# Keys projected once, their exchanged half taken from PSUM by two half-lane products, and the scan placed anew

### What does this kernel compute?

```python
def _rotary(x, pos):
    half = x.shape[-1] // 2
    ...
    x1, x2 = x[..., :half], x[..., half:]
    return jnp.concatenate([x1 * cos - x2 * sin, x1 * sin + x2 * cos], axis=-1)

h = _rms_norm(x, norm_mix[i])
proj = h @ w_in[i]
q, k, v, g, u = jnp.split(proj, [...], axis=-1)
ret = _retention(q, k, v, g, ret_gn_gain[i])     # 4 heads of 128; q and k go through _rotary
ssm = _s5(u, ...)                                # complex diagonal scan, both directions
x = x + jnp.concatenate([ret, ssm], axis=-1) @ w_out[i]
h = _rms_norm(x, norm_ffn[i])
x = x + _conv_ffn(h, w_up[i], conv_w[i], conv_b[i], w_down[i])
```

### Which lines change?

The key is projected once, not twice, into 64 slots' worth of groups instead of 80 (SLOTS); in a key's slot VectorE makes the COS product from all 128 lanes and the SINS product from two times 64 lanes, reading the other half of the PSUM bank, and GpSimd subtracts. The exchanged key columns leave the weight. The scan's operations are spread anew over the slots. The last normalised quarter of a head (`on`, b4 = 3) is made in slot 2 of the next head, and its gating in slot 3. Cut to its core:

```diff
-SCAN_AT = {0: [1] * 20, 1: [2] * 4 + [0] * 16, 2: [0] * 5 + [1] * 15, 3: [2] * 4 + [1] * 5 + [0] * 11, 4: [0] * 20}
+SCAN_AT = {0: [2] * 4 + [1] * 8 + [0] * 8, 1: [4, 0] + [1] * 8 + [0] * 10, 2: [0] * 8 + [1] * 2 + [1, 2] * 4 + [1] * 2,
+           3: [4, 0, 2, 2, 1, 1, 1, 1] + [0] * 12, 4: [0] * 20}
 ACROSS_AT = {0: [0] * 20, 1: [0] * 5 + [3] * 15, 2: [3] * 5 + [0] * 15, 3: [0] * 20, 4: [0] * 20}
...
+        SLOTS = (0, 1, 2, 3, 4, 6, 8, 10, 12, 13, 14, 15, 16, 17, 18, 19)
+        def bank_of(h, n):
+            return (h * len(SLOTS) + SLOTS.index(n)) % 4
...
-                    if hh > 0 and (n in (14, 16, 18, 19)):
-                        b4 = (14, 16, 18, 19).index(n)
...
+                    if hh > 0 and n in (14, 16, 18):
+                        pool_gate(gpsimd, s, hh - 1, (n - 14) // 2)
+                    if (hh > 1 and n == 3) or (hh == 4 and n == 19):
+                        pool_gate(gpsimd, s, hh - 2 if n == 3 else 3, 3)
...
-            gpsimd.wait_ge(*v_r[s, h, n])
+            gpsimd.wait_ge(*v_r[s, h, n - 1 if which else n])
...
-            gpsimd.tensor_tensor(out=dst[:, tsl], in0=r1[rr], in1=r2[rr], op=ALU.add).then_inc(*g_rot(s, h, which, ui))
+            gpsimd.tensor_tensor(out=dst[:, tsl], in0=r1[rr], in1=r2[rr], op=ALU.subtract if which else ALU.add).then_inc(*g_rot(s, h, which, ui))
...
         def dve_rot(vector, s, h, n):
...
+            if n < 12:
+                vector.tensor_tensor(out=r1[ui % 2], in0=bank, in1=COS[:, tsl], op=ALU.mult)
+                vector.tensor_tensor(out=r2[ui % 2][H0, :], in0=bank[H1, :], in1=SINS[H1, tsl], op=ALU.mult)
+                vector.tensor_tensor(out=r2[ui % 2][H1, :], in0=bank[H0, :], in1=SINS[H0, tsl], op=ALU.mult).then_inc(*v_r(s, h, n))
+            else:
+                dst, table = (r1, COS) if n % 2 == 0 else (r2, SINS)
+                vector.tensor_tensor(out=dst[ui % 2], in0=bank, in1=table[:, tsl], op=ALU.mult).then_inc(*v_r(s, h, n))
...
         def dve_ret(vector, s, h, n):
...
+            if n == 2 and h > 0:
+                dve_on(vector, s, h - 1, 3)
...
-            if n in (13, 15, 17, 19):
...
+            if n in (13, 15, 17) or (n == 19 and h == 3):
+                dve_on(vector, s, h, (n - 13) // 2)
...
         def pe_group(tensor, s, h, n):
-            m = h * 20 + n - 4
+            m = h * len(SLOTS) + SLOTS.index(n) - 4
...
-                    w = wq[1 if n < 12 else 0][:, kt, part * 128:(part + 1) * 128]
...
+                    w = wk[:, kt, :] if n < 12 else wq[:, kt, part * 128:(part + 1) * 128]
...
-    w_in_a = np.ascontiguousarray(np.concatenate([inter(q), inter(k), g, v, u], axis=1))
+    w_in_a = np.ascontiguousarray(np.concatenate([inter(q), k, g, v, u], axis=1))
```

More of the change, by code:

```diff
@@ L25 @@
 SIN_SCALE = 6.283185
-WIN_COLS = 3584
+WIN_COLS = 3072
 WIN = 410
@@ L263, in emit @@
         M.top = MBASE + 120 * 1024
-        wq = [M.alloc(4096, BF16, "p (k n) -> p k n", k=8) for _ in range(2)]
+        wq = M.alloc(4096, BF16, "p (k n) -> p k n", k=8)
+        wk = M.alloc(2048, BF16, "p (k n) -> p k n", k=8)
+        M.top += 2048
         wg = M.alloc(2048, BF16, "p (k n) -> p k n", k=8)
@@ L322, in emit @@
         l_ws, p_sum, a_Sx, v_Sx = [sig("l_ws%d" % i, 16) for i in range(2)], sig("p_sum"), sig("a_Sx"), sig("v_Sx")
-        l_wq, l_wg = [sig("l_wq0", 16), sig("l_wq1", 16)], sig("l_wg", 16)
+        l_wq, l_wk, l_wg = sig("l_wq", 16), sig("l_wk", 16), sig("l_wg", 16)
         p_grp, a_gs, v_r, g_rot, g_qf, g_qb = sig("p_grp"), sig("a_gs"), sig("v_r"), sig("g_rot"), sig("g_qf"), sig("g_qb")
@@ L341, in emit, with unit_q, unit_k @@
         a_ss3, g_rs3, v_yo, st_y = sig("a_ss3"), sig("g_rs3"), sig("v_yo"), [sig("st_y%d" % i, 16) for i in range(2)]
-        UNIT_V, UNIT_U = 20480, 24576
-        def unit_q(which, h):
-            return (which * 4 + h) * 2048
+        UNIT_V, UNIT_U = 16384, 20480
+        def unit_q(h):
+            return h * 2048
+        def unit_k(h):
+            return 8192 + h * 1024
         def unit_g(h):
-            return 16384 + h * 1024
+            return 12288 + h * 1024
         def wI_unit(off, ncols):
@@ L441, in load_head @@
                 if h > 0:
-                    sync.wait_ge(*p_grp[s, h - 1, 11])
-                sync.dma_start(out=wq[1], in_=wI_unit(unit_q(1, h), 256)).then_inc(*l_wq[1](s, h))
+                    sync.wait_ge(*p_grp[s, h - 1, 10])
+                sync.dma_start(out=wk, in_=wI_unit(unit_k(h), 128)).then_inc(*l_wk(s, h))
             else:
@@ L446, in load_head @@
                     sync.wait_ge(*p_grp[s, h - 1, 19])
-                sync.dma_start(out=wq[0], in_=wI_unit(unit_q(0, h), 256)).then_inc(*l_wq[0](s, h))
+                sync.dma_start(out=wq, in_=wI_unit(unit_q(h), 256)).then_inc(*l_wq(s, h))
         def sp_heads(sync, s):
@@ L552, in pool_program @@
             gpsimd.iota(out=nidx, pattern=[[1, 256]], base=0, channel_multiplier=0, allow_small_or_imprecise_dtypes=True).then_inc(*c_pool("nidx"))
-            gpsimd.dma_start(out=wI_unit(UNIT_V, 512), in_=w_in_cols(2560, 512)).then_inc(*cv_v(0))
-            gpsimd.dma_start(out=wI_unit(UNIT_U, 512), in_=w_in_cols(3072, 512)).then_inc(*cv_u(0))
+            gpsimd.dma_start(out=wI_unit(UNIT_V, 512), in_=w_in_cols(2048, 512)).then_inc(*cv_v(0))
+            gpsimd.dma_start(out=wI_unit(UNIT_U, 512), in_=w_in_cols(2560, 512)).then_inc(*cv_u(0))
             for h in range(4):
-                gpsimd.dma_start(out=wI_unit(unit_g(h), 128), in_=w_in_cols(2048 + h * 128, 128)).then_inc(*cv_h[h](0))
-                gpsimd.dma_start(out=wI_unit(unit_q(1, h), 256), in_=w_in_cols(1024 + h * 256, 256)).then_inc(*cv_h[h](1))
-                gpsimd.dma_start(out=wI_unit(unit_q(0, h), 256), in_=w_in_cols(h * 256, 256)).then_inc(*cv_h[h](2))
+                gpsimd.dma_start(out=wI_unit(unit_g(h), 128), in_=w_in_cols(1536 + h * 128, 128)).then_inc(*cv_h[h](0))
+                gpsimd.dma_start(out=wI_unit(unit_k(h), 128), in_=w_in_cols(1024 + h * 128, 128)).then_inc(*cv_h[h](1))
+                gpsimd.dma_start(out=wI_unit(unit_q(h), 256), in_=w_in_cols(h * 256, 256)).then_inc(*cv_h[h](2))
             gpsimd.wait_ge(*c_dve["pw"])
@@ L614, in pool_heads, with pool_gate @@
                         across += 1
-                    if hh > 0 and (n in (14, 16, 18, 19)):
-                        b4 = (14, 16, 18, 19).index(n)
[L617 to L620, removed]
+                    if hh > 0 and n in (14, 16, 18):
+                        pool_gate(gpsimd, s, hh - 1, (n - 14) // 2)
+                    if (hh > 1 and n == 3) or (hh == 4 and n == 19):
+                        pool_gate(gpsimd, s, hh - 2 if n == 3 else 3, 3)
+        def pool_gate(gpsimd, s, h, b4):
+            gpsimd.wait_ge(*v_on[s, h, b4])
+            gpsimd.wait_ge(*a_gs[s, h, b4])
+            dst = mixT[:, h, b4 * 512:(b4 + 1) * 512]
+            gpsimd.tensor_tensor(out=dst, in0=on[b4 % 2], in1=dst, op=ALU.mult).then_inc(*g_mixr(s, h, b4))
         def pool_across(gpsimd, s, m, o):
@@ L783, in act_heads @@
                         scalar.wait_ge(*p_grp[s, hh, n])
-                        scalar.activation(out=mixT[:, hh, n * 512:(n + 1) * 512], in_=pbf((hh * 20 + n) % 4), func=AF.Silu).then_inc(*a_gs(s, hh, n))
+                        scalar.activation(out=mixT[:, hh, n * 512:(n + 1) * 512], in_=pbf(bank_of(hh, n)), func=AF.Silu).then_inc(*a_gs(s, hh, n))
                     if hh > 0:
@@ L1154, in dve_heads @@
                 for n in range(20):
-                    if hh < 4 and n >= 4:
+                    if hh < 4 and n >= 4 and n in SLOTS:
                         dve_rot(vector, s, hh, n)
@@ L1165, in dve_rot @@
         def dve_rot(vector, s, h, n):
-            tb, part = divmod((n - 4) % 8, 2)
             ui = (n - 4) // 2
-            dst, table = (r1, COS) if part == 0 else (r2, SINS)
+            tsl = slice(ui % 4 * 512, (ui % 4 + 1) * 512)
+            bank = pbf(bank_of(h, n))
             vector.wait_ge(*p_grp[s, h, n])
[L1170 to L1174, removed]
+            if n % 2 == 0:
+                if ui >= 2:
+                    vector.wait_ge(*g_rot[s, h, 1 - (ui - 2) // 4, (ui - 2) % 4])
+                elif h > 0:
+                    vector.wait_ge(*g_rot[s, h - 1, 0, 2 + ui])
+            if n < 12:
[5 more added lines that the diff above has]
+                vector.tensor_tensor(out=dst[ui % 2], in0=bank, in1=table[:, tsl], op=ALU.mult).then_inc(*v_r(s, h, n))
         def dve_ret(vector, s, h, n):
@@ L1203, in dve_ret, with dve_on @@
                 inst.then_inc(*v_Sm(s, h, c))
-            if n in (13, 15, 17, 19):
[L1205 to L1211, removed]
+            if n in (13, 15, 17) or (n == 19 and h == 3):
+                dve_on(vector, s, h, (n - 13) // 2)
+        def dve_on(vector, s, h, b4):
+            vector.wait_ge(*a_ors[s, h, b4])
+            if b4 >= 2:
+                vector.wait_ge(*g_mixr[s, h, b4 - 2])
+            elif h > 0:
```

(17 more changed lines are left out.)

### What did one profiled run look like?

How to read it: one execution, slowest core, us unless ns; L and a number is a source line. 1 busy time by engine, 2 the same in 40 slices (tenths; PEclk the granted TensorE clock), 3 DMA queues, 4 the chain that set the end, 5 groups by cost and what they waited for, 6 DMA issues and landing times.

```text
span 2960.3 us, 45867 instructions; the slowest of 8 cores (2924.9 to 2960.3 us)
## 1 busy us (share of the span) xinstructions
PE 2586.3 (87%) x14664; PEld 1379.6 (47%) x14664; DVE 1900.5 (64%) x2800; ACT 1258.6 (43%) x2027; POOL 997.1 (34%) x1214
## 2 busy tenths in 40 slices
PE   0184987899999999988789999999988789999998
PEld 0142543444545544544454545545544454545544
DVE  7953577645747745596946856745596946847744
ACT  1243232544635524423455635524423455625533
POOL 3002187322313312147622323312147622313322
PEclk9796998987999999999999999999999999999999
DMA  9348588857223244500247323234400248333242
GB/s 107 80 101 188 100 101 102 180 171 241 86 98 103 86 142 150 167 22 26 82 162 259 139 86 114 86 142 150 168 22 26 105 155 270 115 96 103 84 157 79
DMA packets 117208, 359.11 MB, mean 121 GB/s; under 512 B 12704, under 2 KB 51232, under 8 KB 100768
## 3 DMA queue, kind: packets, MB, share of 16 engines
q1 hardware_dynamic: 77472, 320.53, 33.3%
q0 software_dynamic: 39504, 35.65, 9.6%
HBM read 321.55 MB, written 89.13 MB: 139 GB/s over the span
## 4 chain that ended last, share of the span: by engine, by line
PE 70%; DVE 11%; issue 6%; DMA 4%; POOL 4%; SPq 2%; ACT 2%; DVEq 0%; POOLq 0%; ACTq 0%
PE ph L1624 28%; PE ph L1609 15%; PE ph L1451 6%; PE ph L1584 6%; PE ph L1403 3%; DVE big L1050 2%; PE ph L1372 2%; DMA big<-wU_s 2%; PE ph L1567 1%; DMA big<-x 1%; SPq L511 1%; PE ph L1344 1%; PE ph L1421 1%; DVE big L1229 1%; PE ph L1345 1%
## 5 line engine op out<-in xcount | busy, mean ns | idle before, releaser
L1624 PE MATMUL ph<-big 128*128 128x412 bf16 (+2 forms) x5280 | 946.9, 343 | 22.3 <-DVE big L1302 11.8
L1624 PEld LDWEIGHTS ph<-big 128*128 128x128 bf16 x5280 | 521.6, 99 | 446.6 <-issue 38.6
L905 ACT ACTIVATE big<-ph,big 128x410 f32<-128x410 f32 (+1 forms) x660 | 455.1, 693 | 342.9 <-PE ph L1624 334.0
L1297 DVE SCALAR_TENSOR_TENSOR big<-ph,big 128x410 f32<-128x410 f32 (+2 forms) x660 | 420.7, 640 | 202.4 <-ACT big L905 202.1
L680 POOL TENSOR_TENSOR big<-big 128x410 bf16<-128x410 f32 (+2 forms) x330 | 323.1, 980 | 595.5 <-ACT big L887 595.5
L1451 PE MATMUL ph<-big 128*128 128x512 bf16 x1920 | 457.2, 388 | 0.3 <-DVE big L1174 0.3
L1609 PE MATMUL ph<-big 128*128 128x512 bf16 x2112 | 457.3, 379 | 0.0
L1302 DVE SCALAR_TENSOR_TENSOR big<-ph,big 128x410 f32<-128x410 f32 (+1 forms) x660 | 391.5, 635 | 0.0
L1609 PEld LDWEIGHTS ph<-big 128*128 128x128 bf16 x2112 | 206.6, 98 | 248.5
L1451 PEld LDWEIGHTS ph<-big 128*128 128x128 bf16 x1920 | 190.5, 100 | 205.0 <-issue 16.5
L589 POOL TENSOR_SCALAR big<-big 128x1 f32<-128x1 f32 x144 | 42.6, 296 | 704.5 <-ACT big L894 421.3
(11 more groups left out here) (183 smaller groups left out, 3106.4 us busy)
## 6 DMA issues: line engine op xcount, KB each, us to landing
big<-wU_s SPq DMA_DIRECT2D x99, 1024.0 KB, 5.6
big<-x SPq DMA_DIRECT2D x96, 512.0 KB, 5.2
x_s<-big SPq DMA_DIRECT2D x48, 512.0 KB, 3.4
big<-x_s SPq DMA_DIRECT2D x48, 512.0 KB, 5.1
y<-big SPq DMA_DIRECT2D x48, 512.0 KB, 3.4
big<-wD_s SPq DMA_DIRECT2D x3, 5632.0 KB, 28.3
big<-wI_s SPq DMA_DIRECT2D x24, 512.0 KB, 3.8
big<-s5sum_s SPq DMA_DIRECT2D x6, 2048.0 KB, 13.9
```

What stands on the lines that cost most here:

```text
L905: scalar.activation(out=acc[slot_of(gi, k)][vg][:, 0:b - a], in_=pbf((k % 2) * 2 + vg)[:, off:off + b - a], func=AF.Identity, scale=cw[:, ...
L1297: vector.scalar_tensor_tensor(out=A_[:, lo:n], in0=pbf((k % 2) * 2 + vg)[:, off + lo - 1:off + n - 1], scalar=cw[:, vg * NCT + c, 0:1], in ...
L1624: inst = tensor.matmul(pbf((k % 2) * 2 + vg)[:, 0:z1 - z0], lhsT=wup[n % NWU][:, kt, vg, (c % 2) * 128:(c % 2 + 1) * 128], rhs=h2T[:, kt, ...
```

### How fast was the old version?

| | us |
|---|---|
| median of 3 runs | 2939.52 |
| lowest | 2937.64 |
| profiled execution, its own time | 2961.79 |
| its span | 2960.3 |
| spans of its 8 cores | 2924.9 to 2960.3 |
| busy: TensorE matmul / VectorE / ScalarE / GpSimd | 2586.3 / 1900.5 / 1258.6 / 997.1 |

### Did it help?

The edit cost 2.2% of the run time.

The changed kernel took 3012.79 us in the median of 4 runs (lowest 3008.72); the kernel before took 2941.09 us beside it. The ratio is 1.0221 with a 95% interval of 1.0187 to 1.0255, about 65 us more. It is slower, clear of noise; whether by more than 2% the interval leaves open. The profiled execution took 3009.27 us, its span 3007.7 us; over the cores 2991.6 to 3007.7. (Now and then the cores of one die run some per cent longer at a lower clock; medians contain such runs, ratios leave them out.)

The account below looks back on a forecast made before the run. The prediction took no one engine as the limit throughout the four heads of a sequence; its terms summed to +5 to -5 us a sequence, three times, so no change: 2938 us, range 2900 to 2968.

Parts of the forecast that it names:

- TensorE's 31 us a sequence lie off the path: Four heads of a sequence: 16 projection groups removed, about 1.9 us each, 31 us of TensorE, mostly not setting the time.
- the added 11 us of VectorE can fill its 37 us of idle time: Middle sequence's 213 us: one product more for each of 16 key blocks, 11 us, could go into VectorE's 37 idle us.
- a product costs its 0.68 us: Key blocks on VectorE: a half-lane product costs what a full one does (707 ns against 683 ns).
- the chain starts some 20 us later by the placement and gets 10 back from TensorE's relief: Head 1: GpSimd's `across` chain starts some 20 us later; about 10 us return as TensorE no longer holds up rotations.
- head 0 would end 3 us sooner and the second half have 5 us less in it: Head 0 loses four scan operations, gains four products, 3 us sooner; second half has about 5 us less VectorE work.
- The strongest way to the other side: GpSimd's late start costs all 20 us in each sequence, TensorE's relief returns nothing: 3000 us; slower by over 2%: 0.08.
- the smaller conversion of the weights: At the kernel's start: a smaller weight conversion may give a few us.

### Why was the prediction wrong?

The forecast was no change, 2938 us with a range of 2900 to 2968; measured were 3012.79 us beside 2941.09, ratio 1.0221. The main cause is the product more on VectorE for each key block. With the keys projected once and nothing else changed the kernel was 1.45% slower, some 43 of the 65 us; with the two half-lane products replaced by one of 128 lanes (which leaves out the exchange of the halves), and TensorE's saving kept, only 0.38% was left. The other third is the new placement of the scan: 0.66% by itself in the kernel before, 0.8% on top of the keys, most of it VectorE's idle time behind a stretch of slots without scan operations.

*That TensorE's 31 us a sequence lie off the path: right.* In the stretch from the first key rotation to the start of GpSimd's chain of sixty `across` operations VectorE was busy 49.39 of 49.70 us before, in the one behind it 84.98 of 90.90; in between GpSimd set the pace. With 16 groups fewer a sequence and VectorE's products as many as before, the kernel got no faster (1.0038). Only the new placement brought TensorE onto the path, at the end of head 0.

*That the added 11 us of VectorE can fill its 37 us of idle time: the step that failed.* The idle time was an average over the stage. 27.5 us of it lay in the 50 us of GpSimd's chain (VectorE busy 22.47 us), where only 4 of the 16 key blocks fall. The other 12 stand in the stretches where VectorE was full, and what was added there went into the time. With the keys projected once alone, VectorE was busy 5.8 us more before the chain, which started 6.2 us later (55.9 for 49.7 from the first key rotation); from the chain's end to the last query product VectorE was busy 5.0 us more, and it took 99.8 us instead of 90.9, the rest being mostly waits at the last queries. With the end that is 15.5 us in the middle sequence and some 45 in the three.

*That a product costs its 0.68 us: too low, and it was the size of a row and not the step from one operation to the next.* The key blocks of head 0 came 1.5 us further apart (5.49 for 3.95). Three products took steps of 0.71 where two full ones took 0.60. And the order made the scan dearer: the second scan operation, now side by side with the first, where GpSimd's rotation goes in between, took 2.29 us instead of 1.69; with the last product moved behind the first scan operation, the longest there took 1.23.

The Trainium skill (SBUF — State Buffer, "Who interferes with whom") says that a VectorE instruction with two SBUF inputs contends with a GpSimd instruction that reads SBUF, by an exclusive lock, and that one with at most one SBUF input, outside the modes that use two ports, does not. The traces fit, with the keys projected once: a rotation that takes 1.27 us alone and began at 1273.42 ended at 1275.66, 1.12 us after the scan operation ahead of it (1274.54), and the scan operation behind it ended 1.08 us later (1276.74); the products, with one input in PSUM, took 0.68 or 0.69 us, beside a rotation or not. The Trainium skill (VectorE: DVE Perf Modes, "Two Vector instructions with no wait between them") has it too, as a model, that an instruction whose input or output starts in another quarter of the partitions than the last one's in the same memory starts only when every earlier one on VectorE has finished. The traces agree: behind a full-lane product of 0.68 or 0.69 us the next instruction began after 0.60, so the two overlap, and around half-lane products, each with its input or output in the other half, it began after 0.70 to 0.72, when the one ahead had ended.

*That the chain starts some 20 us later by the placement and gets 10 back from TensorE's relief: the start was near, in part by luck, and the return wasn't there.* It started 16.3 us later, but 6.2 of it by the products and 10.1 by the placement. The forecast counted eight `in` operations (those of the scan inside blocks), 12 us, as coming on top in head 1; the placement puts twelve there for eight, four more. What it left out is the hole: with no scan operation in head 0's last eight slots VectorE waited there for TensorE, and to the chain's start it stood idle for 8.3 us, where the same kernel with the old placement had it idle for 0.75. The chain then took 50.2 us for 50.0: GpSimd was busy 43.83 of those 50.00 us before, and the one wait in it that the trace lists, 0.43 us, was for its own work. There was nothing to win from TensorE, and the forecast names no row for its 10 us.

*That head 0 would end 3 us sooner and the second half have 5 us less in it: neither.* From the first key rotation, head 1's first scaled copy of the keys on VectorE came 4.5 us later (38.3 for 33.8), and from the chain's end to the last query product it took 5.3 us longer.

*The strongest way to the other side,* that GpSimd's late start costs all of its 20 us a sequence, 3000 us, was near in number, but it named the placement alone, which is a third. The later last quarter shows no gain (with the scan's old placement 1.0138 with it, 1.0145 without), nor does the smaller conversion of the weights: the first key rotation of the first sequence came at 355.8 to 361.3 us over the cores, for 353.9 to 358.0 before.

Left open: what TensorE's saving is worth with two products a block and the products apart from each other, and so whether the 0.38% that was left is the bunching alone, wasn't tried. Why the waits at head 3's last queries grew with the keys projected once stays open too.

### What carries over to other kernels?

Work moved from one engine to another is priced in the stretch in which it falls: an idle share averaged over a stage says nothing, and a cut at the marks where the limit changes hands shows which stretch would pay. Slots left without work for the engine that sets the pace are a loss too, if it then waits there for another. Work on the engine that sets the pace is priced by the step from one instruction to the next, in its new order. On VectorE, products that read PSUM lost nothing beside GpSimd's rotation here (0.68 or 0.69 us), and scan operations with both inputs in SBUF took up to 2.29 us instead of 1.22: put the first kind where GpSimd is released.

### What did the runs show of the hardware?

A product of 64 lanes took 683 to 692 ns and one of 128 lanes 684; half the lanes saved nothing, and the overlap with the next instruction was lost (steps of 0.70 to 0.72 for 0.60 us). That the changes from half to half cost the overlap, and not the 64 lanes, shows in two 64-lane copies in the same half of the kernel before: the second began 1.01 us after the first, which took 1.09.

```profile
1454.34 1.09 DVE L837 CAST big<-big 64x1792 bf16<-64x1792 f32 x1
1455.35 0.28 DVE L838 CAST big<-big 64x240 bf16<-64x240 f32 x1
```

A scan operation of 128x1024 among head 0's key blocks took 1.22 us, 1.69 or 2.29, by how much of GpSimd's rotation lay in its way: none of it, about half a microsecond, or all of the 1.12 us for which it held VectorE off.
